# Differential attention: the score matmuls of two row halves, issued half by half instead of in pairs

### What is the reference?

```python
def diff_attention(q, k, v, lam, subln_g, lam_init):
    ...
    def block(args):
        qi, bi = args
        s = jnp.einsum("bqhcd,bkhcd->bhcqk", qi, k,
                       preferred_element_type=jnp.float32) * scale
        q_pos = bi * Q_BLOCK + jnp.arange(Q_BLOCK)
        mask = key_pos[None, :] <= q_pos[:, None]
        s = jnp.where(mask, s, -jnp.inf)
        p = jax.nn.softmax(s, axis=-1)
        a = (p[:, :, 0] - lam * p[:, :, 1]).astype(v.dtype)
        return jnp.einsum("bhqk,bkhe->bqhe", a, v)
    ...
```

### What was edited?

The scores are issued one map at a time: all matmuls of r = 0 with their mask, and then those of r = 1. Each map's scores wait for the exponential of the same map of the unit before, and no longer for both. The matmuls, their operands and their banks are the same.

```diff
--- before.py
+++ after.py
@@ -1643,31 +1643,25 @@
                                              tok[j][:, t, h * P:(h + 1) * P], c.ident[:])
                 mm.then_inc(laid, 1)
 
-            def score(u):
-                h, t = UNITS[u]
+            def score(m):
+                h, t = UNITS[m // 2]
+                r = m % 2
                 n = (t + 1) * P
-                if u:
-                    pe.wait_ge(exped, 2 * u)
-                at = h * SEQ + t * P
-                q = [[x[half(r), at:at + P] for x in parts[1]] for r in range(2)]
+                if m >= 2:
+                    pe.wait_ge(exped, m - 1)
+                q = [x[half(r), h * SEQ + t * P:h * SEQ + (t + 1) * P] for x in parts[1]]
                 for b in range((n + BANK - 1) // BANK):
                     width = min(BANK, n - b * BANK)
                     diag = (b + 1) * BANK >= n
                     at = h * SEQ + b * BANK
-                    k = [[x[half(r), at:at + width] for x in parts[0]] for r in range(2)]
-                    to = [c.ps[:, S_BANK[r] + b, 0:width] for r in range(2)]
-                    for r in range(2):
-                        nc.tensor.matmul(to[r], q[r][0], k[r][0], start=True, stop=False,
-                                         skip_group_check=True)
-                    for r in range(2):
-                        nc.tensor.matmul(to[r], q[r][0], k[r][1], start=False, stop=False,
-                                         skip_group_check=True)
-                    for r in range(2):
-                        nc.tensor.matmul(to[r], q[r][1], k[r][0], start=False, stop=not diag,
-                                         skip_group_check=True)
-                for r in range(2):
-                    nc.tensor.matmul(to[r][:, width - P:width], c.identb[:], c.maskb[:], start=False,
-                                     stop=True, skip_group_check=True).then_inc(scored, 1)
+                    k = [x[half(r), at:at + width] for x in parts[0]]
+                    to = c.ps[:, S_BANK[r] + b, 0:width]
+                    nc.tensor.matmul(to, q[0], k[0], start=True, stop=False, skip_group_check=True)
+                    nc.tensor.matmul(to, q[0], k[1], start=False, stop=False, skip_group_check=True)
+                    nc.tensor.matmul(to, q[1], k[0], start=False, stop=not diag, skip_group_check=True)
+                nc.tensor.matmul(c.ps[:, S_BANK[r] + b, width - P:width], c.identb[:],
+                                 c.maskb[:], start=False, stop=True,
+                                 skip_group_check=True).then_inc(scored, 1)
 
             def turn(n):
                 t = UNITS[n][1]
@@ -1698,9 +1692,11 @@
                 lay(x)
             pe.wait_ge(low, NP)
             score(0)
+            score(1)
             for n in range(NU + 2):
                 if n + 1 < NU:
-                    score(n + 1)
+                    score(2 * n + 2)
+                    score(2 * n + 3)
                 if 1 <= n <= NU:
                     turn(n - 1)
                 if n >= 2:
```

### Where does the old version spend its time?

How to read it: one execution, slowest core, us unless ns; L and a number is a source line. 1 busy time by engine, 2 the same in 40 slices (tenths; PEclk the granted TensorE clock), 3 DMA queues, 4 the chain that set the end, 5 groups by cost and what they waited for, 6 DMA issues and landing times. The chain is left out here.

```text
span 3231.0 us, 36829 instructions
## 1 busy us (share of the span) xinstructions
PE 2850.8 (88%) x13326; PEld 2310.5 (72%) x13334; DVE 1942.0 (60%) x2177; ACT 1447.5 (45%) x2104; POOL 481.2 (15%) x393
## 2 busy tenths in 40 slices
PE   6999887899997999799897997799979699999991
PEld 5887566788885666688686885678758588888880
DVE  3576653443443555243543786689572589999983
ACT  3444334223333666334243345433432277777760
POOL 0001310000002666100000000000000033444430
PEclk9899889899997999899998997899999799999995
DMA  3110000113445665112211110011203499999985
GB/s 87 33 50 17 0 26 28 46 46 105 150 165 133 128 132 109 50 53 98 79 46 55 47 39 1 1 53 46 92 29 117 146 367 389 380 376 376 374 331 210
DMA packets 221254, 404.64 MB, mean 125 GB/s; under 512 B 73153, under 2 KB 73281, under 8 KB 221120
## 3 DMA queue, kind: packets, MB, share of 16 engines
q1 hardware_dynamic: 211904, 386.04, 35.8%
q0 software_dynamic: 9216, 16.80, 1.4%
HBM read 360.51 MB, written 59.05 MB: 130 GB/s over the span
## 5 line engine op out<-in xcount | busy, mean ns | idle before, releaser
L2648 DVE TENSOR_TENSOR ex_w<-ex_raw,ex_w 128x2048 fp32r<-128x2048 f32 x192 | 435.9, 2289 | 57.5 <-ACT ex_w L2595 55.0
L2595 ACT ACTIVATE ex_w<-ex_raw 128x2048 fp32r<-128x2048 f32 x192 | 364.0, 1916 | 94.5 <-DMA ex_raw<-in_w_down_e 33.8
L2525 PE MATMUL ps<-ex_w,ex_xT 128*128 128x512 f32 x1536 | 366.5, 395 | 8.1 <-DVE ex_xT L2657 8.0
L2525 PEld LDWEIGHTS ps<-ex_w,ex_xT 128*128 128x128 f32 x1536 | 287.3, 189 | 70.6 <-DVE ex_xT L2657 9.1
L813 DVE TENSOR_TENSOR bs_t<-arena,bs_t 128x1024 fp32r<-128x1024 f32 x72 | 88.1, 1224 | 229.2 <-ACT bs_t L773 229.2
L655 DVE SCALAR_TENSOR_TENSOR arena<-arena,small 128x1023 f32<-128x1023 f32 (+9 forms) x168 | 213.4, 1270 | 3.5
L1120 POOL TENSOR_TENSOR fa_pl<-fa_p,fa_ph 128x512 fp32r<-128x512 f32 x192 | 191.7, 1012 | 104.6 <-ACT fa_ph L1237 96.3
L773 ACT ACTIVATE bs_t<-arena 128x1024 fp32r<-128x1024 f32 x72 | 76.4, 1061 | 270.2 <-PE ps L748 242.8
L2525 PE MATMUL ps<-ex_w,ex_hT 128*128 128x512 f32 x768 | 186.1, 398 | 7.3 <-DVE ex_hT L2668 7.3
L746 PE MATMUL ps<-bs_t,bs_w 128*128 128x512 f32 x448 | 175.8, 392 | 10.6 <-DVE bs_w L816 8.7
L746 PE MATMUL ps<-gb_t,gb_w 128*128 128x512 f32 x384 | 153.6, 400 | 24.2 <-DVE gb_w L816 9.1
(11 more groups left out here) (402 smaller groups left out, 6776.9 us busy)
## 6 DMA issues: line engine op xcount, KB each, us to landing
ex_raw<-in_w_gate_e SPq DMA_DIRECT2D x64, 1024.0 KB, 13.1
ex_raw<-in_w_up_e SPq DMA_DIRECT2D x64, 1024.0 KB
ex_raw<-in_w_down_e SPq DMA_DIRECT2D x64, 1024.0 KB, 13.4
arena<-in_w_in SPq DMA_DIRECT2D x108, 512.0 KB, 3.5
arena<-in_x SPq DMA_DIRECT2D x4, 2048.0 KB, 13.1
arena<-in_w_out SPq DMA_DIRECT2D x16, 512.0 KB, 6.9
x_kept<-arena SPq DMA_DIRECT2D x16, 512.0 KB, 2.6
arena<-expert_out SPq DMA_DIRECT2D x8, 1024.0 KB, 12.7
```

What stands on the lines that cost most here:

```text
L2525: mm = nc.tensor.matmul(out, l, r, start=(k == 0 and n == 0), stop=(k == kc - 1 and n == 2))
L2595: nc.scalar.activation(half_of(part[m][0], h), raw[m][:, h * W // 2: (h + 1) * W // 2], ACT.Identity).then_inc(high[m], 1)
L2648: V.tensor_tensor(half_of(part[m][1], h), raw[m][:, h * W // 2: (h + 1) * W // 2], half_of(as_f32(part[m][0]), h), ALU.subtract)\
```

### How fast was the old version?

| what | value |
|---|---|
| median of 3 runs | 3233.13 us (3226.88 to 3233.29) |
| profiled execution: its own time, its span | 3233.29 us, 3231.0 us |
| busy share of the span: TensorE, VectorE, ScalarE | 88%, 60%, 45% |
| dense stage ahead, 1920 to 1953 us: TensorE busy, granted clock | 28.59 of 33.00 us, 0.99 |
| attention stage, 1953 to 2096 us: TensorE busy, granted clock | 105.05 of 143.00 us, 0.82 |
| the same stage: VectorE busy, ScalarE busy | 90.19 us, 69.44 us |
| the same stage: TensorE idle before score matmuls (L1660) until an exponential (L1739) ended | 34.4 us, 22 times |

### What did the forecast say?

The prediction took a per-unit loop through TensorE, ScalarE and VectorE as the bound. Long units +3 us, short units +6 us, higher clock 6 us back: about +3 us, 3236 us, range 3220 to 3251.

### Did it help?

Slower: a run takes 0.83% more time than it did.

| kernel | median, us | ratio to before (95% interval) | attention stage, us | granted clock in it | TensorE busy in it, us |
|---|---|---|---|---|---|
| before | 3231.24 | | 145.1 | 0.83 | 108.28 |
| after | 3256.94 (3253.37 to 3258.86) | 1.0083 (1.0072 to 1.0095) | 176.2 | 0.73 | 163.73 |

Both medians are of four runs; the one above the prediction was of three. The changed kernel is slower by 25.7 us. The profiled executions differ by 30.9 us (spans 3231.0 and 3261.9 us), since that of the changed kernel, at 3264.2 us, lies above its median. So the whole loss lies in the stage.

The account below looks back on a forecast made before the run.

Parts of the forecast that it names:

- Two maps issued one after the other no longer share the array, about 24 us.: Score matmuls on TensorE: halves written one after the other stop sharing; 55,296 columns in 32 units, about 24 us.
- The second switch to the mask costs 0.1 to 0.2 us per unit.: Scores on TensorE: a second switch to the mask adds an estimated 0.1 to 0.2 us per unit.
- TensorE idles less, so its clock rises to about 0.9 and gives back 6 us.: Attention stage: clock from 0.82 to about 0.9 shrinks 105 us of busy TensorE by 9 us, 6 on the path.
- The early release takes about one exponential off each long unit.: Unit loop: first half's scores need not wait for the second exponential; about -1.3 us per eight-tile unit.
- The copy of the turned tiles still stands behind both maps' scores.: Unit loop: the copy stays behind both halves' scores on TensorE, so the first exponential can't start earlier.
- A unit of four to eight tiles: Attention units of that length: costs and early release come out near +0.1 us each, +3 us over 20.
- Units of one to three tiles, where TensorE never idles, lose 1.6 us per head.: Short units following a long one: no wait can pay, about +1.6 us per head, +6 us.
- The worst case, a clock that stays where it is, 3246 us.: Attention stage: granted clock unchanged and each serial column paid, 3246 us; chance of slower 0.36.
- The balance of serial columns against early release: Eight-tile unit: +1.35 and +0.15 us against about -1.3 us.

### Why was the prediction wrong?

It forecast no change (3236 us, +3 us), and the kernel is 25.7 us slower. The main cause: the change puts the first map's mask, a matmul over 128 rows, between the products of the two maps, each over 64 rows. The second map's products then start only behind that mask; every product holds the array alone, and TensorE is granted half its clock for more of the stage (94 of 176 us, against 49 of 145 us before). With nothing but that mask moved behind the second map's products, the changed kernel took 3227.40 us, no different from before (ratio 0.9992, interval 0.9982 to 1.0003), at a clock of 0.83 in the stage in place of 0.73.

Step by step:

- *Two maps issued one after the other no longer share the array, about 24 us.* That they no longer share in the changed kernel is right: single 64-row matmuls of 512 columns have the step of 0.23 us that a pair had. The reason was wrong. With the masks moved out of the way, or made 64 rows high, the products overlap again in the order of the change; the time from a unit's first score matmul to its last mask, summed over the units, fell from 95 to 61 and 60 us. The row behind this in the changed kernel is the mask's: it starts 0.33 us after the last product, not 0.23, and the next map's first product 0.15 us after it. The 24 us are the columns at the step of full clock, which the stage mostly did not have: the change without the early release, with both maps waiting for both exponentials, cost 65 us (3295.89 us), where the prediction had 24 us and 0.1 to 0.2 us per unit for it. The Trainium skill (TensorEngine Tiling (Array Packing), section Tiling Modes, Key Properties) says that tiles of the array work independently and in parallel, and that a change of the tiling mode drains TensorE; the trace agrees, with pairs at 0.23 us without a full-height matmul between them and single matmuls at 0.23 us with one.
- *The second switch to the mask costs 0.1 to 0.2 us per unit.* Somewhat low. Against products of 128 rows at full clock, the step to the mask between the maps is 0.10 us longer, the one behind it 0.12 us, and the next 0.03 us. That is 0.24 us per unit, or some 8 us over 32 units, as an estimate.
- *TensorE idles less, so its clock rises to about 0.9 and gives back 6 us.* This step failed by direction, and it is the largest. TensorE was busy for 163.73 of 176.24 us, against 108.28 of 145.10 us before, and its granted clock fell from 0.83 to 0.73. Less idling by itself did go with a higher clock: with the wait for both exponentials put back it was 0.64, and the early release raised it to 0.73. But the loss of sharing had taken more. In one stretch the clock stayed at half for 27.31 us, though TensorE was busy in 26.52 of them; 64-row products ran one by one there, and 512 columns took 0.43 us. The steps between units tell where the time went: in the units of six to eight key tiles those that can be paired in the two traces, eleven in all, grew by 24 of the stage's 31 us. At full clock units of seven and eight tiles grew by about 0.55 us only (5.51 to 6.05 us for eight), which would be 6 of the 24 us; the other 18 are the clock's, as an estimate. A seven-tile unit at half the clock took 8.29 us, against 4.99 to 5.94 us before. With the same order, waits and columns, but products of 128 rows, the clock was 0.96 and the stage 38 us shorter. At full clock in both, that kernel's units of four, seven and eight tiles were 0.33 us shorter and those of two and three 0.5 us, some 11 us over all units; about 27 of the 38 us are then left for the clock, as an estimate.
- *The early release takes about one exponential off each long unit.* Right, and of worth: putting back the wait for both exponentials, with all else as changed, cost 39 us (3295.89 us), at a clock of 0.64 in place of 0.73.
- *The copy of the turned tiles still stands behind both maps' scores.* Right as a mechanism: ScalarE's waits for the turning grew from 68.9 to 101.4 us. A unit of four to eight tiles was expected to lose about 0.1 us net; at full clock it was 0.15 us with four tiles and 0.55 us with seven or eight.
- *Units of one to three tiles, where TensorE never idles, lose 1.6 us per head.* About right: over the last three heads the steps of these units grew by 1.2 us per head.
- *The worst case, a clock that stays where it is, 3246 us.* Too mild. That the clock could fall while TensorE was busier was not thought of. The terms of the sum without the clock's 6 us give 3242 us; the 3246 us are not worked out.

The balance of serial columns against early release was nearly as forecast, and even better, as long as the clock held: with full-height products, which can't share and keep the clock, the change of order and waits was worth 25 us (3245.61 to 3220.64 us). What turned it into a loss was half-height matmuls that ran alone.

### What carries over to other kernels?

In these runs two streams of 64-row matmuls shared the array only where no 128-row matmul stood between them, and in full only where they were issued close together. Look for "x2" with the step of one in the timeline, and put masks and other full-height matmuls behind both streams. Before more TensorE work is accepted in exchange for an earlier start, ask at which clock it will run: read the granted clock of the stage after the change, not only its idle time. An early release that costs sharing can be had with part of the sharing kept; in this kernel the two then balanced (3227.40 us, no different from before).

### What did the runs show of the hardware?

- The granted clock of this stage went with three things, and busy time alone does not tell it. One is the height of the matmuls: 0.94 and 0.96 with products of 128 rows (TensorE busy 119 of 160 and 118 of 138 us). The second is how much of the 64-row products overlapped, estimated from their starts, columns and clock. In the kernels that wait for both exponentials it was 0.83 where nearly all did, 0.75 at about 60%, and 0.64 where none did (184 of 211 us busy). The third is the early release, which leaves fewer pauses: with it the clock was 0.81 and 0.83 at about 40%, and 0.73 where none did. Why the height matters to the clock stays open; whether the data have a part in it was not tried.
- The stage began at half clock in every run. Full clock came 11 and 15 us into it with products of 128 rows, 22 us with pairs of 64 rows in the kernel before, and 36 us in the changed kernel.
- Matmuls of the second row half started ahead of some of the first half's that were issued before them, but with a lag: with six products for each map, the second map's started 0.75 us after the first's (1985.71 to 1986.46 us), two products late. What limits this look-ahead was not tried.
